# Awaiting the last gates by parts, alternating the halves of the score rows, and summing squares on VectorE ahead of the matmuls

**Profiler page.** One profiled execution on the slowest core, in us unless ns is written; L12 is line 12 of the kernel. 1 busy time (PEld: TensorE's weight loads), 2 busy tenths in 40 slices (PEclk: granted clock), 3 DMA queues, 4 the chain that ended last, 5 costly groups with the idle time before them and its releaser, 6 DMA issues.

```text
span 1505.2 us, 26993 instructions
## 1 busy us (share of the span) xinstructions
PE 1484.6 (99%) x10806; PEld 1371.5 (91%) x10806; DVE 1064.7 (71%) x1581; ACT 730.3 (49%) x853; POOL 310.3 (21%) x306
## 2 busy tenths in 40 slices
PE   8999999999999999998999999999999999999998
PEld 8989998999999999997888888888999888899986
DVE  6657676699999999845555555566877577787753
ACT  5366654545454554544444444445444457754441
POOL 3000000011100111126666667760000010000000
PEclk9999999999999999999999999999999999999999
DMA  8643354577666678887888888875555553355552
GB/s 311 203 152 138 129 173 168 185 244 245 230 228 211 216 254 278 285 302 271 290 287 288 289 289 291 290 278 187 191 196 197 195 183 119 131 181 192 190 194 80
DMA packets 56697, 329.76 MB, mean 219 GB/s; under 512 B 7536, under 2 KB 7584, under 8 KB 25232
## 3 DMA queue, kind: packets, MB, share of 16 engines
q1 hardware_dynamic: 36288, 259.01, 50.3%
q0 software_dynamic: 20304, 69.21, 12.6%
HBM read 294.64 MB, written 33.55 MB: 218 GB/s over the span
## 4 chain that ended last, share of the span: by engine, by line
PE 96%; DVE 2%; ACT 1%; issue 1%; DMA 0%; DVEq 0%; ACTq 0%
PE ub L1909 18%; PE ub L1911 17%; PE ub L1910 17%; PE acc L1909 11%; PE acc L1911 11%; PE acc L1910 11%; PE acc L2151 3%; PE acc L2022 1%; PE mb L2046 1%; PE mb L1911 1%; PE mb L1910 1%; PE mb L1909 1%; PE mb L2032 0%; PE acc L2126 0%; DMA resid<-in_x 0%
## 5 line engine op out<-in xcount | busy, mean ns | idle before, releaser
L963 DVE TENSOR_TENSOR wl<-raw,wh 128x2048 fp32r<-128x2048 f32 x244 | 560.3, 2299 | 203.2 <-ACT wh L555 137.9
L1909 PE MATMUL ub<-xh,wh 128*128 128x256 f32 x2168 | 608.8, 281 | 1.7 <-DVE wl L1189 0.8
L1911 PE MATMUL ub<-xh,wl 128*128 128x256 f32 x2168 | 601.0, 277 | 0.0
L1910 PE MATMUL ub<-xl,wh 128*128 128x256 f32 x2168 | 601.0, 277 | 0.0
L1909 PEld LDWEIGHTS ub<-xh,wh 128*128 128x128 f32 x2168 | 407.3, 188 | 10.2 <-issue 6.1
L1910 PEld LDWEIGHTS ub<-xl,wh 128*128 128x128 f32 x2168 | 408.8, 189 | 0.1
L555 ACT CAST wh<-raw 128x2048 fp32r<-128x2048 f32 x184 | 351.0, 1909 | 116.3 <-DMA raw<-in_wstream 116.0
L1911 PEld LDWEIGHTS ub<-xh,wl 128*128 128x128 f32 x2168 | 407.1, 188 | 0.0
L1909 PE MATMUL acc<-wh,ah 128*128 128x512 f32 x512 | 200.6, 392 | 3.9 <-issue 3.9
L1910 PE MATMUL acc<-wl,ah 128*128 128x512 f32 x512 | 200.2, 391 | 0.0
L1911 PE MATMUL acc<-wh,al 128*128 128x512 f32 x512 | 200.1, 391 | 0.0
(11 more groups left out here) (377 smaller groups left out, 1765.2 us busy)
## 6 DMA issues: line engine op xcount, KB each, us to landing
raw<-in_wstream SPq DMA_DIRECT2D x244, 1024.0 KB, 4.9
gates<-gst POOLq DMA_DIRECT2D x16, 1024.0 KB, 14.7
gl_in<-gates POOLq DMA_DIRECT2D x64, 256.0 KB, 3.7
hidden<-hid POOLq DMA_DIRECT2D x60, 256.0 KB, 4.9
hid<-hidden POOLq DMA_DIRECT2D x60, 256.0 KB, 3.6
resid<-in_x SPq DMA_DIRECT2D x2, 512.0 KB, 4.1
rb<-in_rel POOLq DMA_DIRECT2D x1, 1024.0 KB, 6.0
wb<-in_ffn_post_g POOLq DMA_DIRECT2D x2, 512.0 KB, 5.2
```

The source lines that it names most:

```text
L963: v.tensor_tensor(wl[:, slot, :], raw[:, slot, :], wh[:, slot, :].bitcast(F32), ALU.subtract).then_inc(w_low, 1)
L1909: pe.matmul(dst, sh, mh, start=first, stop=False)
L1910: pe.matmul(dst, sh, ml, start=False, stop=False)
L1911: return pe.matmul(dst, sl, mh, start=False, stop=last)
```

**Old kernel.**

| what | value |
|---|---|
| time, median of 3 (lowest to highest) | 1507.1 us (1505.38 to 1509.45) |
| the profiled execution: its own time, its span | 1506.85 us, 1505.2 us |
| TensorE (PE) busy | 1484.6 us, 99% of the span |
| VectorE (DVE), ScalarE (ACT), GpSimd (POOL) busy | 71%, 49%, 21% |
| granted clock of TensorE, mean of the span | 0.996 |
| granted clock 670 to 680, 680 to 690, 690 to 700, 700 to 720 us | 1.00, 0.74, 0.91, 1.00 |
| pitch of the value stage's matmuls at granted clock 1.00 | 0.23 us |
| attention's score matmuls (L2022, halves in turn), 4 passes from 147.50 us: the next matmul starts at | 147.93 us |
| L935 ACT gr<-hs 128x1024 (squares), from 1296.77 us | 1.05 us |
| L1735 DVE hs<-hs,gl 128x1024, from 1293.89 us | 1.23 us |

**Reference program.**

```python
# first block, expert layer (per 128 tokens), 8 heads x 2 halves of 64, 128 keys, 16384 experts
q = (xb @ wq).reshape(128, 8, 2, 64)
s1 = einsum('thd,hnd->thn', q[:, :, 0], keys[:, 0])
s2 = einsum('thd,hnd->thn', q[:, :, 1], keys[:, 1])
v1, i1 = top_k(s1, 16);  v2, i2 = top_k(s2, 16)
...                                             # best 16 of the 256 pairs -> expert e, gate g
a = gelu(einsum('thkd,td->thk', u[e], xb)) * g
out = einsum('thk,thkd->td', a, v[e])

# second block, mixer
y_lru = rg_lru(x_lru, ...) * gelu(gate_lru)     # 512 wide
y = concatenate([rms_norm(y_lru, g_lru_out), rms_norm(y_attn, g_attn_out)])
x = x + rms_norm(y @ w_o, mix_post_g)
```

**Modification.** The DMAs of the last token group of gates signal one semaphore for each quarter of the experts (`g_last`); GpSimd waits for the first quarter before it loads the first gates, and for the other three after value step 3. The scores' loops are swapped, so that the two halves of the rows alternate head by head. In the mixer, ScalarE squares before it writes `xh`, VectorE adds the four slices of squares into one, TensorE sums that one with two matmuls instead of eight, and the last matmuls wait for `xl` two slices at a time.

```diff
+        g_last = [sem(f"g_last{k}") for k in range(4)]
+        sum_ok = sem("sum_ok")
...                                    # GpSimd, store_gates(tg), quarter c
-                                   ).then_inc(g_out[tg % 2], 16)
+                                   ).then_inc(g_last[c] if tg == TG - 1 else g_out[tg % 2], 16)
...                                    # GpSimd, ahead of the value stage
             for k in range(2):
-                pool.wait_ge(g_out[k], TG // 2 * 4 * 16)
+                pool.wait_ge(g_out[k], (TG // 2 - k) * 4 * 16)
+            pool.wait_ge(g_last[0], 16)
             for k in range(4):
                 load_gates(k, k)
...
             for j in range(4):
                 value_step(0, j)
+            for c in range(1, 4):
+                pool.wait_ge(g_last[c], 16)
             with pool.Fori(1, 15) as i:
...                                    # ScalarE, mixer
             act.wait_ge(yq_ok, 1)
+            act.activation(gr[:, :, :], hs[:, :, :], ACT.Square).then_inc(yq_ok, 1)
             for t in range(LT):
                 act.activation(xh[:, t, :], hs[:, t, :], ACT.Copy, scale=cols[:, 8, t:t + 1]).then_inc(yh_ok, 1)
-            act.activation(gr[:, :, :], hs[:, :, :], ACT.Square).then_inc(yq_ok, 1)
...                                    # VectorE, mixer
             v.tensor_tensor(hs[:, :, :], hs[:, :, :], gl[:, :, :], ALU.mult).then_inc(yq_ok, 1)
-            v.wait_ge(yq_ok, 1)
+            v.wait_ge(yq_ok, 2)
+            link(v.tensor_tensor(gr[:, 0:2, :], gr[:, 0:2, :], gr[:, 2:4, :], ALU.add))
+            v.tensor_tensor(gr[:, 0, :], gr[:, 0, :], gr[:, 1, :], ALU.add).then_inc(sum_ok, 1)
             for t in range(LT):
                 v.wait_ge(yh_ok, t + 1)
                 v.scalar_tensor_tensor(xl[:, t, :], ...)
...                                    # TensorE, acc_tail, ahead of a chunk's first matmul
                             pe.wait_ge(w_low, c + j + 1)
+                            if ready is not None:
+                                ready(j)
...                                    # TensorE, scores of part n
-                for s in range(2):
-                    rows = slice(SUB * s, SUB * s + SUB)
-                    for h in range(4):
+                for h in range(4):
+                    for s in range(2):
+                        rows = slice(SUB * s, SUB * s + SUB)
                         last = pe.matmul(acc[:, 2 * k + s, h * NKEY:(h + 1) * NKEY],
                                          pqT[rows, 4 * k + h, tt * P:tt * P + P],
                                          keysT[rows, 4 * k + h, :], start=True, stop=True)
...                                    # TensorE, mixer
-            pe.wait_ge(yq_ok, 2)
+            pe.wait_ge(sum_ok, 1)
             for tt in range(TT):
-                for t in range(LT):
-                    last = pe.matmul(acc[:, 3, tt:tt + 1], gr[:, t, tt * P:tt * P + P], ones[:, 0:1],
-                                     start=t == 0, stop=t == LT - 1)
+                last = pe.matmul(acc[:, 3, tt:tt + 1], gr[:, 0, tt * P:tt * P + P], ones[:, 0:1],
+                                 start=True, stop=True)
             last.then_inc(ss_ps, 1)
-            pe.wait_ge(yl_ok, LT)
             acc_tail(CO + 2, CO + 2, [(xh[:, 0:2], xl[:, 0:2]), (xh[:, 2:4], xl[:, 2:4])],
-                     beside=lambda: pe.wait_ge(ss_sb, 1), fresh=True)
+                     beside=lambda: pe.wait_ge(ss_sb, 1), fresh=True,
+                     ready=lambda j: pe.wait_ge(yl_ok, 2 * j + 2))
```

More of the change, by code:

```diff
@@ L1971, in acc_chunk, with acc_tail @@
                 ins.then_inc(c_done, 1)
-            def acc_tail(c, cmod, halves, beside=None, fresh=False):
+            def acc_tail(c, cmod, halves, beside=None, fresh=False, ready=None):
                 many = len(halves)
```

**Estimate beforehand.** TensorE, busy 99% of the span, was taken as the bound. 1507.1 - 5.5 (gates) - 1.5 (scores), with 0 for the mixer, gave 1500.1; predicted 1500.3 us, range 1497.0 to 1505.0.

**After the run.** New time over old: 0.9976, so close to no change.

| what | before | after |
|---|---|---|
| time, median of 22 runs each (lowest to highest) | 1509.36 us (1503.15 to 1514.16) | 1504.9 us (1500.47 to 1508.87) |
| ratio of the times, 95% interval | | 0.9976 [0.9965, 0.9987] |
| the profiled execution: time, span | 1506.85, 1505.2 us | 1504.91, 1503.4 us |
| TensorE busy, mean granted clock | 1484.6 us, 0.996 | 1484.8 us, 0.999 |

The ratio is 3.6 us off 1509 (2.0 to 5.3): faster by 0.24%, and about half of the 6.8 us forecast. In the page's line of granted clock all 40 slices of 38 us read 9 in both kernels, so a dip of a few microseconds can't be seen there and the value stage has to be looked at by itself. First the chain that ended last of the changed kernel, at the scores, at the start of the value stage (two lines) and behind it, to be held against the earlier trace rows; columns start, length, what.

A forecast was written before the change was run, and what follows sets the result against it.

The forecast's parts named there:

- The gates: Value stage: loading after the first quarter of gates nearly closes TensorE's 3.87 us gap, keeps the clock up; 5.5 us saved.
- The scores: Attention's score matmuls: alternating halves cuts 32 passes from 2.75 to 1.8 us; 1.5 us saved in all.
- The mixer: Mixer: 4 passes instead of 16 save 1.3 us, but VectorE delivers wl some 1.7 us later; net 0.
- way to slower: Early gate loads delay stores and hidden rows, late VectorE chain delays the norm: some 4 us more, 1511; slower 0.03.

**Why the prediction was half right.**

The forecast was 6.8 us less (1500.3 against 1507.1; its own terms add up to 7.0, or 1500.1, and nothing says where the 0.2 went); measured were 3.6 less (2.0 to 5.3). It gave 0.70 to more than 0.3% less, and 0.24% came. The places where time was won and lost were those that it named; the size of its largest term was wrong, and a loss in the mixer was left out of the sum.

**The gates: the step that failed.** The prediction read in one profiled execution that TensorE stands 3.87 us ahead of the first value step and then runs 6.8 us at the lower of its two clocks, and took 5.5 us of it as what awaiting the first quarter of the gates saves in every run. In the pair of traces it did save exactly 5.5 us. But that execution was the bad case of a race. The gate loads are issued within a few tenths of a microsecond of the end of a hidden step, which also asks for the next weight chunk of 1 MB. Where they are issued at most 0.2 us ahead of the chunk, the first row takes 6.2 us; where they are half a microsecond ahead of it, 3.6; without it, 3.0. The same code, the kernel before, had a gap of 3.9 us with 6.8 us of low clock in one trace and a gap of 2.1 us with none in the other. In four traces of kernels that await all gates as before, what awaiting them by parts would have saved was 5.5, 4.2, 1.0 and 0 us, a mean of 2.7. That the chunk is what the loads meet was shown by holding that one chunk back until the first gate row had landed, with the gates awaited whole: 3.0 us for the row, gap 1.1 us, and no low clock.

The mean granted clock of all runs says how often the low clock comes. It is 0.999 in the six traces without a low clock at this place, 0.997 in the one with 3.4 us of it and 0.996 in the one with 6.8 us. In 88 runs of kernels that await the gates whole it was 0.996 or 0.997 in 33, 0.998 in 38 and 0.999 in 17. In 40 runs with the gates by parts it was 0.998 in 4 and 0.999 in 36, and with the chunk held back 0.999 in 12 of 12. No trace was kept of a run at 0.998, so what such a run loses isn't known; that they are so rare without the race says that most of them lose something to it. If a run at 0.996 or 0.997 loses 4.85 us (the mean of 5.5 and 4.2), one at 0.999 0.5 (the mean of 1.0 and 0) and one at 0.998 something between, the part is worth 2.1 to 4.0 us on average, an estimate.

The times don't settle it more closely. The gates by parts alone gave 2.9 us less (0.5 to 5.1), and holding the chunk back, which removes the same race, gave 5.6 us less (3.0 to 8.0).

This is the main cause of the measured outcome: the change takes away a wait that lies between 0.6 and 3.9 us from run to run, and a low clock that only some runs have in full, so it is worth some 2 to 4 us (2.7 by the four traces) where 5.5 were booked. What is left of the gap, 1.1 us in every trace with the gates by parts, goes with loads that came in only behind the last stores and two rows of `hidden`: they were issued 15.3 us earlier, and the first row was there 3.6 us earlier. The prediction had them one or two microseconds behind the last store; it was 3.8.

**The scores: right in the trace.** 32 passes were to fall from 2.75 to 1.8 us and 1.5 us in all to be won. The two numbers fit only if the hand-over of some 0.2 us is added to the 1.8, which the sum doesn't write out; 1.8 alone would have given 1.9. The passes fell to 1.99, twice, and some 1.5 us (1.4 to 1.6) were won in each of the three traces with the loops swapped; up to the value stage at most 0.3 of it was lost again. With the scores swapped alone the kernel took 0.9989 [0.9973, 1.0004] of the time before, which fits 1.5 us and doesn't show it by itself. Alternating halves start a pass every 62 ns, where runs of eight on one half had 86. The Trainium skill ("TensorE: Matmul & The Clock Gate", section "Part 3: Packing small matmuls — row/col tiling") says that a weight load overlaps matmuls in flight only when it goes to other rows of the array. The pace of 62 against 86 ns fits that. The "only" isn't borne out by the other stages: with all 128 rows in use, matmuls and weight loads are each recorded as busy for the whole of a window of 10 us, at a pitch of 113.3 ns.

**The mixer: the wait was foreseen, its end was not.** The prediction had the four passes win 1.3 us and the later `wl` take them back, in sum 0. The trace of the changed kernel has 1.34 won and 1.44 lost at that wait. It then loses 0.6 us more at a wait for the norm's diagonal, which VectorE makes later in the same program order; with the mixer changed alone that was 0.55. The prediction named this delay only in its way to slower. So the part costs 0.7 us by both traces; by the times it costs 2.1 us alone (between 0.3 gained and 4.7 lost), so that any loss over the 0.7 is open.

**The sum.** 2.1 to 4.0 (gates) + 1.5 (scores) - 0.7 (mixer) = 2.9 to 4.8 us, against 3.6 measured (2.0 to 5.3). With the four traces' 2.7 it gives 3.5, but four traces can't vouch for a match that close.

**What hid it.** The profiled pair differs by 1.8 us in span, which would have suggested a still smaller change. In the changed kernel's execution the second feed-forward ran at a pitch of 117.8 ns a matmul, in the other at 113.3, which is 3.8 us. It isn't the mixer that does this: with the mixer untouched that stage ran slow in two traces (gates alone, scores alone), with the mixer changed alone it ran fast, and the first feed-forward, far ahead of the mixer, was slow in three of eight. What picks the pace was not found. In none of the eight traces did it change within an unbroken run of matmuls; it was another only behind a wait or a change of shape.

The two paces stand in the times too. The 22 runs of the changed kernel fall into three groups, 1500.5 to 1501.5, 1503.6 to 1505.1 and 1507.4 to 1508.9 us, whose medians lie 3.8 and 3.3 us apart, as with none, one or both feed-forwards slow. The kernel before has three such groups, wider (1503.2 to 1507.1, 1509.0 to 1510.5, 1512.0 to 1514.2). Group by group the changed kernel is 4.6, 5.1 and 5.3 us ahead, but only 3 of its 22 runs are in the fastest group, where the kernel before has 9. So part of what is missing from the forecast may be the paces. Whether that is chance, or any edit of the kernel shifts them, is open: both traces of the unchanged kernel had both stages fast, and each of the six traces of edited kernels had exactly one slow. With both stages fast and the widest gap the unchanged kernel took 1506.85 us, and 13 of its 22 runs took 1508.98 or more, which slow stages in those runs would explain.

**What to carry to other kernels.**

A wait in one profile is one draw from several. Where a transfer on the critical path is issued within a microsecond of another large one, look at whether they meet, take a second trace of the same kernel or read the mean clock of all its runs, and book the mean and not the worst case. Taking such a race away, by an earlier wait or by holding the other transfer back, removes the bad case: here the median of 22 runs fell by 4.5 us and their spread went from 11.0 us to 8.4. And before moving work to the engine that feeds the next operand, follow its program order past the wait that you save, to the norm and the root behind it.

**What the runs showed of the hardware.**

A stream of weight load and matmul pairs with 256 columns ran at a pitch of 113.3 or of 117.8 ns, with the granted clock at 1.00 and TensorE busy throughout. Both occurred at the same instructions in different executions; the pace changed only at an interruption (a semaphore wait, a transpose, a short matmul) and held over hundreds of matmuls. In the hidden stage, of two stretches of some 800 matmuls (284 to 371 and 371 to 467 us) exactly one ran at 117.8 ns in every trace: the second in five, the first in three. Each feed-forward's gate and up stage differs by 3.8 us between the two. Two such stages, and the race at the gates, are enough for most of the spread of one kernel's runs (1503.15 to 1514.16 us in the kernel before).

A gap of 3.9 us at the value stage was followed by 6.8 us at the lower clock in one trace and by 3.4 us in another; gaps of 2.1 us and less were followed by none.

In the kernel before a weight chunk was asked for at 654.99 us, while 4 MB of gate stores were being issued; no packet of a weight chunk moved between 652 and 660 us, and the weights' queue then ran beside the stores at about 250 KB a microsecond. So the chunk began to move only some 5 us after it was asked for, and it landed after 10.7 us, where 4.9 is the median of all chunks. What made it wait, if not the stores, was not tried. TensorE did not wait for this chunk: its next idle time is the gap at 682 us.
